# Another order of operand splits, sums and weight splits around the first visits of two feed-forward stages

## The diff under test

On ScalarE and VectorE the splits e = 6 and 7 of halves 0 and 2 move from ahead of the second visit's first weights to behind them, where those of half 2 partly stood already. Split 4 of half 2, two sums of half 2 (n = 2, 3) and its split 5 leave their old places in and behind the mixing; the four weight blocks of the first visit are split in the mixing's last unit instead of two there and two behind the norm. The order in which the splits of half 0 or 2 wait for one another follows.

```diff
 # ScalarE
-                if e >= 5:
-                    act.wait_ge(x_lo[h], NSPL * (half // 2) + e)
+                if e >= 6:
+                    act.wait_ge(x_lo[h], NSPL * (half // 2) + (5, 7)[e - 6])
 ...
                     if second:
                         x_high(2 * which + 1, 5)
-                        if which == 1:
-                            x_high(2, 6)
+                        x_high(2 * which, 6)
                         x_high(2 * which + 1, 6)
 ...
-                        if which == 1:
-                            x_high(2, 7)
+                        x_high(2 * which, 7)
                         x_high(2 * which + 1, 7)
 ...
             def first_visit(which):
                 second = (0, NB * which), 1
-                if which == 0:
-                    for e in (4, 5, 6, 7):
-                        x_high(0, e)
+                x_high(2 * which, 4)
+                x_high(2 * which, 5)
                 first_silu(which, 0)
                 x_high(2 * which + 1, 4)
 ...
-                    if u == 6:
-                        x_high(2, 4)
                     if u == 0:
                         act.wait_ge(m_ut, 2)
+                    if g == NU - 1:
+                        for n in range(4):
+                            block_high(1, n)
                     act.wait_ge(m_x, KT * 2 + u + 1)
                     half_square(3, u)
-                if g == NU - 1:
-                    act.wait_ge(m_unit, NU - 1)
-                    block_high(1, A11)
-                    block_high(1, A21)
 ...
             norm_rsqrt(Q_F2 + 2)
-            act.wait_ge(m_unit, NU)
-            block_high(1, A12)
-            block_high(1, A22)
             half_shift(3, 0, 4)
             x_high(3, 0)
             half_shift(3, 4, KT)
-            x_high(3, 1)
-            x_high(2, 5)
-            x_high(3, 2)
-            x_high(3, 3)
+            for e in (1, 2, 3):
+                x_high(3, e)
 # VectorE
             def x_low(half, e):
                 h, j = half % 2, SPLITS[half][e]
                 dve.wait_ge(x_hi[h], NSPL * (half // 2) + e + 1)
+                if e == 6:
+                    dve.wait_ge(x_lo[h], NSPL * (half // 2) + 6)
 ...
                     if second:
                         half_combine(dve, 2 * which + 1, 3)
                         x_low(2 * which + 1, 5)
-                        if which == 1:
-                            x_low(2, 6)
+                        x_low(2 * which, 6)
                         x_low(2 * which + 1, 6)
 ...
-                        if which == 1:
-                            x_low(2, 7)
+                        x_low(2 * which, 7)
                         x_low(2 * which + 1, 7)
 ...
             def first_visit(which):
                 second = (0, NB * which), 1
-                if which == 0:
-                    for e in (4, 5, 6, 7):
-                        x_low(0, e)
+                if which == 1:
+                    half_combine(dve, 2, 3)
+                x_low(2 * which, 4)
                 for n in range(3):
                     half_combine(dve, 2 * which + 1, n)
+                x_low(2 * which, 5)
                 x_low(2 * which + 1, 4)
                 first_product(which, 0)
                 w_low(*second, 0)
 ...
                 if (kind, c, u) == ("w", 2, 5):
                     half_combine(dve, 2, 1)
-                    half_combine(dve, 2, 2)
-                if (kind, c, u) == ("w", 2, 6):
-                    x_low(2, 4)
-                    half_combine(dve, 2, 3)
                 if g == NU - 1:
-                    block_low(1, A11)
-                    block_low(1, A21)
+                    for n in range(4):
+                        block_low(1, n)
 ...
             norm_factor(Q_F2 + 2)
-            block_low(1, A12)
-            block_low(1, A22)
             half_scale(3, 0, KT)
             x_low(3, 0)
-            x_low(3, 1)
-            x_low(2, 5)
-            x_low(3, 2)
-            x_low(3, 3)
+            half_combine(dve, 2, 2)
+            for e in (1, 2, 3):
+                x_low(3, e)
             every_visit(dve, 1, visits)
```

## The computation

```python
ada = jax.nn.silu(c) @ w_ada + b_ada
sh1, sc1, g1, shm, scm, gm, sh2, sc2, g2 = [a[:, None, :] for a in jnp.split(ada, N_ADA, axis=-1)]
h = modulate(rms_norm(x, ln1), sh1, sc1)              # h * (1 + scale) + shift
x = x + 0.5 * g1 * swiglu(h, w_f1_up, w_f1_down)      # (silu(g) * u) @ w_down
h = modulate(rms_norm(x, ln_mix), shm, scm)
...
mix = jnp.concatenate([z_pool, o.astype(x.dtype)], axis=-1) @ w_out
x = x + gm * mix
h = modulate(rms_norm(x, ln2), sh2, sc2)
x = x + 0.5 * g2 * swiglu(h, w_f2_up, w_f2_down)
```

## Baseline

| | |
|---|---|
| time, median of 3 runs | 1939.05 us (1938.94 to 1940.27) |
| profiled execution, its own time | 1940.39 us |
| its span | 1938.6 us |
| TensorE matmul busy | 1860.2 us (96%) |
| VectorE busy | 1254.6 us (65%) |
| ScalarE busy | 751.5 us (39%) |
| GpSimd busy | 483.9 us (25%) |
| mean granted TensorE clock | 0.982 |

### One profiled run, no edit

The page is one execution under the profiler, slowest core; times in us unless marked ns, Lnnn a source line. Parts: engine busy times, 40 slices in busy tenths (PEclk is TensorE's granted clock), DMA queues, the critical chain, the costliest instruction groups (busy, mean ns, idle before and its releaser), DMA issues.

```text
span 1938.6 us, 38079 instructions
## 1 busy us (share of the span) xinstructions
PE 1860.2 (96%) x14215; PEld 1797.2 (93%) x14215; DVE 1254.6 (65%) x2117; ACT 751.5 (39%) x1222; POOL 483.9 (25%) x465
## 2 busy tenths in 40 slices
PE   5799999999989999999999988999999999999997
PEld 3799999999988999988898978999999999999996
DVE  6865665665655766576756686966555555657774
ACT  3522222322333334455546563532233233443342
POOL 0344434334300001103104131443433433200000
PEclk8899999999999999999999988999999999999998
DMA  8244454454698886353333422245445445775651
GB/s 291 85 134 138 147 159 136 145 158 133 209 359 292 274 261 217 100 138 89 96 104 98 123 83 83 88 155 160 138 142 160 133 138 162 231 244 164 190 174 65
DMA packets 342559, 310.00 MB, mean 160 GB/s; under 512 B 16994, under 2 KB 290393, under 8 KB 342441
## 3 DMA queue, kind: packets, MB, share of 16 engines
q1 hardware_dynamic: 342285, 308.43, 50.7%
q10 hardware_dynamic: 164, 0.09, 0.0%
HBM read 236.69 MB, written 71.87 MB: 159 GB/s over the span
## 4 chain that ended last, share of the span: by engine, by line
PE 81%; DVE 10%; ACT 4%; issue 2%; DMA 1%; POOL 1%; SPq 1%; DVEq 0%; ACTq 0%; POOLq 0%
PE banks L819 46%; PE banks L897 22%; PE banks L761 9%; PE banks L767 1%; DVE mwl L1724 1%; DVE xo L1746 1%; ACT mwh L1427 1%; DVE y L489 1%; DMA ai<-in_w_ada 1%; ACT y L1253 1%; ACT xo L1242 1%; DMA araw<-hidden 1%; DVE y L1789 1%; DVE yst L2034 0%; PE banks L1054 0%
## 5 line engine op out<-in xcount | busy, mean ns | idle before, releaser
L819 PE MATMUL banks<-xo,woh 128*128 128x272 f32 x4704 | 780.0, 288 | 10.9 <-DVE wol L1720 10.9
L819 PEld LDWEIGHTS banks<-xo,woh 128*128 128x128 f32 x4704 | 664.8, 189 | 11.3 <-DVE wol L1720 11.3
L819 PE MATMUL banks<-xo,wol 128*128 128x272 f32 x2352 | 486.6, 289 | 0.0
L897 PE MATMUL banks<-xr,woh 128*128 128x272 f32 x2464 | 413.1, 289 | 4.3 <-DVE ada L1872 2.9
L819 PEld LDWEIGHTS banks<-xo,wol 128*128 128x128 f32 x2352 | 368.0, 188 | 0.0
L897 PEld LDWEIGHTS banks<-xr,woh 128*128 128x128 f32 x2464 | 348.6, 188 | 17.5 <-issue 15.6
L1763 DVE TENSOR_TENSOR pp<-pp,banks 128x544 f32<-128x544 f32 x210 | 147.5, 719 | 170.6 <-PE banks L819 170.3
L897 PE MATMUL banks<-xr,wol 128*128 128x272 f32 x1232 | 255.1, 289 | 0.0
L761 PE MATMUL banks<-hh,mwh 128*128 128x384 f32 (+1 forms) x600 | 206.4, 344 | 9.0 <-DVE mwl L1724 7.4
L761 PE MATMUL banks<-hh,mwl 128*128 128x384 f32 (+1 forms) x600 | 197.5, 329 | 0.0
L761 PE MATMUL banks<-hl,mwh 128*128 128x384 f32 (+1 forms) x600 | 197.5, 329 | 0.0
(11 more groups left out here) (244 smaller groups left out, 2206.8 us busy)
## 6 DMA issues: line engine op xcount, KB each, us to landing
ws<-in_w_ffn_up SPq DMA_DIRECT2D x88, 512.0 KB, 5.7
araw<-hidden SPq DMA_DIRECT2D x154, 272.0 KB, 4.0
aiD<-in_w_ada SPq DMA_DIRECT2D x112, 256.0 KB, 4.7
ws<-in_w_in SPq DMA_DIRECT2D x51, 512.0 KB, 4.0
hidden<-xt SPq DMA_DIRECT2D x88, 272.0 KB, 2.5
wq<-in_w_ffn_down SPq DMA_DIRECT2D x88, 256.0 KB, 3.3
wsum<-wq SPq DMA_DIRECT2D x44, 512.0 KB, 3.0
ws<-wsum SPq DMA_DIRECT2D x176, 128.0 KB, 2.7
```

Source lines behind the costliest of these rows:

```text
L819: mm = pe.matmul(pair(j)[:, h, :], w[:, s, P * k:P * (k + 1)], x_operand(h, j, x)[:, k, :], start=(k == 0 and a == 0), stop=(k == 3 and a ...
L897: mm = pe.matmul(ps[4 * (q % 2) + 2 * m + h][:, 0:HB], l[:, down_slot(s), c0 + P * m:c0 + P * (m + 1)], xr[:, x_slot(n), x, HB * h:HB * (h ...
```

## Expected

The prediction took the kernel as bound by TensorE, with only the breaks before the feed-forward stages open to shortening. Gains of 10 to 11.5 us and 4 to 5 us, together about 15, gave 1924.5 us, range 1920 to 1931.

## Measured

Faster: a run takes 0.5% less time than it did.

The kernel after takes 1928.93 us (median of 6 runs, 1925.3 to 1931.92), the kernel before 1939.66 (1937.74 to 1943.23): ratio 0.995, 95% interval 0.9936 to 0.9963. That is 9.7 us less by the ratio. The profiled execution's span is 1927.0 us, and TensorE is busy for 1860.4 us (97%), as much as before.

A forecast was written before the change was run, and what follows sets the result against it.

The forecast's parts named there:

- the smaller term: In front of the second feed-forward's second visit: its first product starts earlier, worth 4 to 5 us.
- the larger one: In front of the first feed-forward's second visit: shorter TensorE wait and no half-clock stretch behind it, 10 to 11.5 us.
- the first entrance: Before the first feed-forward's second visit: sums begin about 9 us earlier, nearly all the 9.1 us TensorE wait goes.
- The clock term: Behind the first feed-forward's TensorE wait: the stretch at granted clock 0.50 goes too, estimated at 2.5 us.
- The second entrance: Before the second feed-forward's second visit: 2.35 and 1.76 us leave the path; four weight copies and about 2.5 us count against.
- The other side: Wait only moves: late low parts delay fifth to seventh products, copies delay last square 2.3 us; about 1941 us, within 0.2% 0.05.

## Review

### Why the prediction was right in total and wrong in one of its two terms

The prediction was 1924.5 us with a range of 1920 to 1931; 1928.93 is inside, and the direction was right. It is inside because the range left room for the loss of the smaller term: the larger one alone, 10 to 11.5 us off 1939.05, makes 1927.6 to 1929.1.

**The main cause is the first entrance: right, and of the right size.** In the kernel before, VectorE made the low parts 5, 6 and 7 of half 0 (an operand less the rounded part that ScalarE writes) in turns with ScalarE, ahead of the sums that the second visit's first product needs, and TensorE stood still for 9.1 us. The prediction said that nearly all of this wait would go, and that the half-clock stretch behind it would go too, 10 to 11.5 us in all. With this half of the change alone the kernel took 1929.17 us beside 1938.78, ratio 0.9949 (0.9935 to 0.9963), 9.9 us, as much as the whole change (0.995). Its trace has 1.2 us of wait and a full clock behind it.

The prediction put the whole of the earlier start down to the low parts 6 and 7. Part of it is low part 5, which the change also moves behind the sums: in the kernel before it ends at 70.02, with 1.26 us of idle time ahead of it. With 6 and 7 moved alone the sums could have begun at 70.0, with 5 moved too at 67.5, so 2.5 of the 9 us are its own.

```profile
68.73 1.29 DVE L1746 TENSOR_TENSOR xo<-y,xo 128x1088 fp32r<-128x1088 f32 x1 [1.26 <-ACT xo L1242]
```

**The clock term was right.** It was estimated at 2.5 us. The kernel before, with nothing changed but 66 useless products in the 9.1 us wait, kept a granted clock of 1.00 where it had 0.50, made about 25 more products by 100 us (3.1 us), and took 6.0 us less in all (ratio 0.9969, 0.9957 to 0.9981). A second trace with a wait of 8.1 us at this place lost 2.0 us behind it, so the size is 2 to 3 us. The Trainium skill says in "TensorE: Matmul & The Clock Gate", section "Part 1: The HAM clock gate", that a gate halves the array's clock according to how busy the array has been; the trace agrees, with 0.50 behind the wait and 1.00 when the wait is filled.

**The second entrance: the term of 4 to 5 us was the step that failed.** The prediction let the second visit of the second feed-forward start 4 to 5 us earlier, and took this for a gain of the same size. Its own terms do not add up to that: 2.35 us for a sum and 1.76 us for two weight low parts, less 1.13 us for two more weight copies and 2.5 us for what comes back on VectorE, is about half a us; only the two gains without the costs make 4.1, so the size had no working under it. With this half of the change alone the kernel took 1938.58 us, ratio 0.9999 (0.999 to 1.0007): no gain. Three things stood between.

- The start was over-sized. Counted from the mixing's last weight low part, the first product comes after 42.88 us instead of 44.35, 1.5 us earlier. At the first scaled tile of half 3 the change was 5.1 us ahead (16.21 against 21.31), at the first sum of half 3 only 3.0. The sums and the low part of half 2 that left the mixing came back in between; with them in the mixing and the rest as after, the scaled tile is 2.3 us later and the sum of half 3 comes at the same 33.2 us.
- The last two low parts grew. They take 4.65 us in the kernel after, beside GpSimd's weight sums, and 2.55 us with the sums of half 2 back in the mixing, where the first product comes at 41.37 us; the prediction had no term for this. In the eight traces, the 151 low parts of this form that overlap no GpSimd instruction take 1.28 to 1.29 us each. The Trainium skill says in "SBUF — State Buffer", section "Who interferes with whom", that a VectorE instruction with two SBUF inputs contends with a GpSimd instruction that reads SBUF; the trace agrees, with 2.38 and 2.35 us for the two low parts beside GpSimd's sums.
- The rest was lost to the clock, which the prediction counted at the first entrance only. TensorE's first visit ended 4.8 us earlier and the second one's operands came only 1.5 us earlier, so its wait before the second visit grew from 1.7 to 5.1 us, and behind it the granted clock was 0.50. Filled with 36 useless products, the same kernel made the following 3528 products in 441.01 us instead of 443.68. With the old order they took 441.26 to 442.82 us in three traces, so the new order loses 0.9 to 2.4 us more here.

From the mixing's last weight low part to the end of the up projection the traces with the old order of the second entrance show 485.6, 487.4 and 487.4 us (the kernel before, the one with the first entrance alone, the one with the first wait filled), those with the new order 486.6 and 487.3. That is the zero that the times show. With the second wait filled it was 484.3 us, and with only the sums and the low part of half 2 back in the mixing 483.4. The one run of that last kernel took 1922.54 us beside 1937.85; of the 6.4 us by which its span is below that of the kernel after (1920.6 against 1927.0), 3.2 are in this stretch and 1.9 in the first down projection, which the edit does not touch.

**The other side** that the prediction named, a wait that only moves, came true at the second entrance in part: the later products of the second visit did not wait, but its first one did. The four weight copies did hold up the last square, which the prediction put at 2.3 us if it happened: in the kernel after the residual is ready at 1189.27 and the square starts at 1191.89, 2.6 us later, behind copies that waited for a transfer of 5.34 us. The norm's factor came 2.7 us earlier all the same (16.19 against 18.91 us).

What stays open: of the 6.0 us that the fill of the first wait brought, only 3.1 are seen at the entrance; the rest shows in one profile at the entrance to the down projection, where the eight traces differ by up to 3.8 us, and its cause is not shown. No run moved GpSimd's sums alone, and the better order, with the sums back in the mixing, has a single run.

### What to carry to other kernels

Write the sum of a term out: gains and costs that are all named can still be added up wrongly. Work taken from ahead of a pipeline's first product is worth its length there plus what the clock loses behind the wait, so look at the granted clock behind each wait of TensorE before sizing it. Where two engines feed one start, moving the early one forward alone buys a longer wait, and that can cost what was won. An operation taken off one stretch is a gain only if it comes back on an engine with time to spare: follow the engine from where the work left to the product that waits, and test two such moves apart, since they need not add.

### What the runs showed of the hardware

Useless products made a kernel 6.0 us faster, which I had sized at 2 to 3.

Where a VectorE operation with two inputs and a GpSimd sum overlapped at the second entrance, the one that began later took longer: a low part begun 1.16 us behind a GpSimd sum took 2.38 us, and one begun 0.06 us ahead of such a sum took 1.29, while that sum took 2.38.

A short wait can cost clock too, and not every time: behind 1.72 us in the kernel before the clock stayed at 1.00, while behind 2.60 us, at the same place in the kernel with the first entrance alone, it was 0.76 and then 0.65:

```profile
1224.70:1227.30 2.60, 0.00 (x0) 0.00 (x0) 2.60 (x4) 1.45 (x4) 2.60 (x2) 1.00 0.00 0
1227.30:1230.00 2.70, 2.69 (x17) 2.69 (x18) 2.70 (x4) 2.59 (x4) 2.54 (x3) 0.76 0.00 0
1230.00:1233.00 3.00, 3.00 (x18) 3.00 (x18) 3.00 (x3) 0.00 (x0) 2.92 (x3) 0.65 0.23 76
```

So traces of one and the same stretch differ by up to 1.8 us (485.6 to 487.4 us above), more than some of the effects that were looked for; distances inside the stretch (44.35, 44.57 and 44.64 us to the second visit's first product in the three traces of the old order) were steadier.
